# The last rows of a gathered sum and the finish behind it, shared out anew among four engines

## The edit

In block 1 the last twelve rows of the second table (slots 116 to 127) all go to VectorE, so TensorE's last row is slot 115. TensorE's sum is copied out of PSUM by ScalarE, multiplied by the gate and added to X by GpSimd, while VectorE still works on its rows. VectorE's own sum is then multiplied and added in two halves of 1024 columns; ScalarE sums the squares of the first half, VectorE those of the second. The final product and the store go by halves as well. Block 0 keeps the old order.

```diff
+LAST_ROWS = 12
...
 def by_tensor(q):
 
-    return (q // SLOTS) % 2 == 1 and q % SHARE == SHARE - 1
+    return (q // SLOTS) % 2 == 1 and q % SHARE == SHARE - 1 and q < 2 * NB * SLOTS - LAST_ROWS
+
+
+def tensor_slots(b):
+
+    return [s for s in range(SLOTS) if by_tensor((2 * b + 1) * SLOTS + s)]
...
-            for b in range(NB):
-                sp.wait_ge(sem("out_ready"), b + 1)
-                sp.dma_start(out.rearrange("o (b p) d -> p (o b) d", p=P)[:, b, :], X[:, b, :]).then_inc(sem("out_stored"), 16)
-            sp.wait_ge(sem("out_stored"), 16 * NB)
+            for n, (b, w) in enumerate(((0, slice(0, D)), (1, slice(0, D // 2)), (1, slice(D // 2, D)))):
+                sp.wait_ge(sem("out_ready"), n + 1)
+                sp.dma_start(out.rearrange("o (b p) d -> p (o b) d", p=P)[:, b, w], X[:, b, w]).then_inc(sem("out_stored"), 16)
+            sp.wait_ge(sem("out_stored"), 16 * 3)
+
+        POOL_MADE = 2 + sum(by_pool(q) for q in range(SLOTS))
...
+            pool.wait_ge(sem("sum_kept"), 1)
+            pool.tensor_tensor(gated_v[:, 1, :], gated_v[:, 1, :], gb2[:, :], ALU.mult).then_inc(sem("pool_made"), 1)
+            pool.wait_ge(sem("pool_made"), POOL_MADE + 1)
+            pool.tensor_tensor(X[:, NB - 1, :], X[:, NB - 1, :], gated_v[:, 1, :], ALU.add).then_inc(sem("pool_made"), 1)
...
-                for s in range(SHARE - 1, SLOTS, SHARE):
+                mine = tensor_slots(b)
+                for s in mine:
...
-                        mm = pe.matmul(bank[c], diag[:, n % 2, :], row(q)[:, c * CW:(c + 1) * CW], start=s == SHARE - 1,
-                                       stop=s == SLOTS - 1)
+                        mm = pe.matmul(bank[c], diag[:, n % 2, :], row(q)[:, c * CW:(c + 1) * CW], start=s == mine[0],
+                                       stop=s == mine[-1])
...
-                for s in range(SHARE - 1, SLOTS, SHARE):
+                for s in tensor_slots(b):
...
             diagonals(1)
+            act.wait_ge(split_used, NCH + sum(len(tensor_slots(b)) for b in range(NB)))
+            act.activation(gated_v[:, 1, :], xn_ps, ACT.Copy).then_inc(sem("sum_kept"), 1)
+            act.wait_ge(sem("sum_kept"), 1)
+            act.wait_ge(sem("pool_made"), POOL_MADE + 2)
+            act.wait_ge(acc_free_dve, Q_WQ + OUT_TILES + 4)
+            act.activation(gated_v[:, 1, 0:D // 2], X[:, NB - 1, 0:D // 2], ACT.Square,
+                           accum_out=ss_part[:, NB - 1, 0:1]).then_inc(sem("ss_ready"), 1)
             root(1)
...
-                dve.wait_ge(sem("row_used"), consumed((2 * b + 1) * SLOTS + SLOTS - 2))
+                dve.wait_ge(sem("row_used"), sum(user(p) == "vector" for p in range(2 * (b + 1) * SLOTS)))
+                if b == NB - 1:
+                    return
                 dve.wait_ge(split_used, NCH + (b + 1) * (SLOTS // SHARE))
...
+            def last():
+                b = NB - 1
+                dve.wait_ge(sem("pool_made"), POOL_MADE + 2)
+                halves = [slice(j * D // 2, (j + 1) * D // 2) for j in range(2)]
+                for w in halves:
+                    link(dve.tensor_tensor(gated_v[:, 0, w], v_ps[:, w], gb2[:, w], ALU.mult))
+                    link(dve.tensor_tensor(X[:, b, w], X[:, b, w], gated_v[:, 0, w], ALU.add))
+                    if w is halves[0]:
+                        dve.sem_inc(acc_free_dve, 1)
+                w = halves[1]
+                link(dve.tensor_tensor_reduce(gated_v[:, 0, w], X[:, b, w], X[:, b, w], 1.0, 0.0, ALU.mult, ALU.add, ss[:, b:b + 1]))
+                dve.wait_ge(sem("ss_ready"), 6 + OUT_TILES)
+                link(dve.tensor_tensor(ss[:, b:b + 1], ss[:, b:b + 1], ss_part[:, b, 0:1], ALU.add))
+                dve.tensor_scalar(ms[:, b:b + 1], ss[:, b:b + 1], 1.0 / D, EPS, ALU.mult, ALU.add).then_inc(sem("ms_ready"), 1)
+                dve.wait_ge(sem("rms_ready"), NORMS + b + 1)
+                link(dve.reciprocal(rinv[:, b:b + 1], rms[:, b:b + 1]))
+                for w in halves:
+                    dve.scalar_tensor_tensor(X[:, b, w], X[:, b, w], rinv[:, b:b + 1], nfin[:, w], ALU.mult, ALU.mult).then_inc(
+                        sem("out_ready"), 1)
...
             second_table(1, iter(()))
-            for _ in finish(1):
-                pass
+            last()
```

## What the kernel has to compute

```python
    def block(args):
        xb, eb, gb = args
        a = jnp.einsum('nd,nhkd->nhk', xb, jnp.take(u_tab, eb, axis=0))
        w = (gb * jax.nn.gelu(a.astype(jnp.float32))).astype(xb.dtype)
        return jnp.einsum('nhk,nhkd->nd', w, jnp.take(v_tab, eb, axis=0))
...
        x_lat = x_lat + m_lat[5] * peer_ffn(hf, peer_wq[l], peer_keys[l], peer_u[l], peer_v[l])
...
    return rmsnorm_2(x_lat, norm_final)

def rmsnorm_2(x, g):
    xf = x.astype(jnp.float32)
    y = xf * lax.rsqrt(jnp.mean(xf * xf, axis=-1, keepdims=True) + EPS)
    return (y * g.astype(jnp.float32)).astype(x.dtype)
```

## The kernel as it stood

| | us |
|---|---|
| median of three runs | 3109.11 |
| lowest and highest | 3108.65 to 3114.5 |
| the profiled execution's own time | 3117.71 |
| its span in the trace | 3116.0 |
| VectorE busy | 2473.3 (79%) |
| TensorE busy | 2133.8 (68%) |
| GpSimd busy | 633.4 (20%) |
| ScalarE busy | 867.2 (28%) |

### Its profile

One profiled execution on the slowest core, in us unless ns is written; L12 is line 12 of the kernel. 1 busy time (PEld: TensorE's weight loads), 2 busy tenths in 40 slices (PEclk: granted clock), 3 DMA queues, 4 the chain that ended last, 5 costly groups with the idle time before them and its releaser, 6 DMA issues.

```text
span 3116.0 us, 24696 instructions
## 1 busy us (share of the span) xinstructions
PE 2133.8 (68%) x8580; PEld 1599.1 (51%) x8580; DVE 2473.3 (79%) x2631; ACT 867.2 (28%) x899; POOL 633.4 (20%) x651
## 2 busy tenths in 40 slices
PE   8999999999999999999978930003565300016564
PEld 7888878888888878888757720001222100002221
DVE  6675679999899876647465689989998799987776
ACT  5545443333334366345234411100000000000000
POOL 0000000000000000000000156743333343333331
PEclk9999999999999999999989965556767655557876
DMA  6454768889888944445324499999999999999995
GB/s 230 177 197 176 297 246 325 331 334 347 327 326 325 354 185 175 149 152 182 115 108 162 153 374 422 422 422 422 422 422 421 422 422 422 422 422 421 422 422 246
DMA packets 133191, 959.57 MB, mean 308 GB/s; under 512 B 14833, under 2 KB 15153, under 8 KB 16881
## 3 DMA queue, kind: packets, MB, share of 16 engines
q0 software_dynamic: 89824, 650.98, 51.3%
q1 hardware_dynamic: 43136, 306.44, 26.7%
q10 hardware_dynamic: 144, 1.05, 0.1%
HBM read 956.27 MB, written 2.13 MB: 308 GB/s over the span
## 4 chain that ended last, share of the span: by engine, by line
PE 57%; DMA 25%; DVE 13%; issue 2%; ACT 1%; POOL 0%; POOLq 0%; SPq 0%; DVEq 0%; ACTq 0%
DMA rows_g<-in_v_tab_dram,idx 17%; PE bank L610 16%; PE bank L611 16%; PE bank L614 16%; DVE rows_g L2435 9%; DMA rows_g<-in_u_tab_dram,idx 7%; PE bank L1084 4%; DMA raw<-in_wstream_dram 1%; PE bank L893 1%; PE bank L642 1%; DVE WL L1628 0%; PE bank L650 0%; PE bank L1029 0%; PE bank L842 0%; POOL rows_g L591 0%
## 5 line engine op out<-in xcount | busy, mean ns | idle before, releaser
L1084 PE MATMUL bank<-rows_g,diag 128*128 128x512 f32 x512 | 372.1, 895 | 905.2 <-DVE bank L2458 643.2
L1628 DVE TENSOR_TENSOR WL<-raw,WH 128x2048 fp32r<-128x2048 f32 x288 | 659.4, 2291 | 295.4 <-ACT WH L1098 288.6
L610 PE MATMUL bank<-WH,UH 128*128 128x512 f32 x1952 | 773.4, 396 | 12.3 <-DVE WL L1628 4.3
L611 PE MATMUL bank<-WL,UH 128*128 128x512 f32 x1952 | 764.9, 392 | 0.0
L614 PE MATMUL bank<-WH,UL 128*128 128x512 f32 x1952 | 764.8, 392 | 0.0
L1098 ACT ACTIVATE WH<-raw 128x2048 fp32r<-128x2048 f32 x288 | 551.8, 1918 | 720.0 <-DMA raw<-in_wstream_dram 702.6
L1084 PEld LDWEIGHTS bank<-rows_g,diag 128*128 128x128 f32 x512 | 142.5, 292 | 1134.2 <-issue 491.4
L2435 DVE CUSTOM_DVE_ANT_0 rows_g<-rows_g,bank 128x2048 f32<-128x2048 f32 x241 | 542.9, 2285 | 26.9 <-DMA rows_g<-in_u_tab_dram,idx 24.1
L2458 DVE SCALAR_TENSOR_TENSOR bank<-rows_g,gate_w,bank 128x2048 f32<-128x2048 f32 x190 | 447.5, 2355 | 122.5 <-DMA rows_g<-in_v_tab_dram,idx 103.6
L610 PEld LDWEIGHTS bank<-WH,UH 128*128 128x128 f32 x1952 | 370.1, 190 | 91.2 <-issue 10.4
L614 PEld LDWEIGHTS bank<-WH,UL 128*128 128x128 f32 x1952 | 369.7, 189 | 78.1
(11 more groups left out here) (373 smaller groups left out, 1543.8 us busy)
## 6 DMA issues: line engine op xcount, KB each, us to landing
raw<-in_wstream_dram SPq DMA_DIRECT2D x288, 1024.0 KB, 4.8
ada_w<-in_ada_dram POOLq DMA_DIRECT2D x96, 1024.0 KB, 7.5
rows_g<-in_u_tab_dram,idx POOLq DMA_INDIRECT x256, 21.4
rows_g<-in_v_tab_dram,idx POOLq DMA_INDIRECT x256, 25.7
X<-in_x_dram SPq DMA_DIRECT2D x4, 512.0 KB, 9.3
c_row<-in_c_rows_dram POOLq DMA_DIRECT2D x1, 2048.0 KB, 9.7
ctx_x<-in_ctx_dram POOLq DMA_DIRECT2D x1, 2048.0 KB, 10.2
gb<-mod_rows POOLq DMA_DIRECT2D x2, 1024.0 KB, 5.9
```

The costliest lines, as they stand in the source:

```text
L610: pe.matmul(o, ah[:, k0 + k, t], wh[:, w], start=first and k == 0, stop=False)
L611: mm = pe.matmul(o, ah[:, k0 + k, t], wl[:, w], start=False, stop=al is None and last and k == nk - 1)
L1084: mm = pe.matmul(bank[c], diag[:, n % 2, :], row(q)[:, c * CW:(c + 1) * CW], start=s == SHARE - 1, stop=s == SLOTS - 1)
L1628: dve.tensor_tensor(WL[:, n % SLOTS_W, :], raw[:, n % SLOTS_W, :], WH[:, n % SLOTS_W, :].bitcast(F32), ALU.subtract).then_inc(lo_ready, 1)
```

## A guess before measuring

Gathers of the second table were taken to set the pace, with VectorE waiting for data. Gains of 4.0 + 4.3 + 0.9 - 0.2 + 1.0 summed to 10.0 us (0.32%); predicted 3099.5 us, range 3095 to 3105.

## Measured

The kernel needs nearly the same time, 0.29% less.

| | before | after |
|---|---|---|
| median of twelve runs each, us | 3110.29 | 3100.58 |
| lowest and highest, us | 3107.15 to 3117.34 | 3098.14 to 3105.91 |
| span of the profiled execution, us | 3116.0 | 3102.8 |
| last landing to the end of the span, us | 25.58 | 15.21 |

The ratio after to before is 0.9971, 95% interval [0.9964, 0.9978]: 0.29% faster, 9.0 us with an interval of 6.8 to 11.2. The forecast was 3099.5.

A forecast was written before the change was run, and what follows sets the result against it.

The forecast's parts named there:

- The last row on VectorE: End of the second table: VectorE takes the last row itself instead of idling 6.65 us for TensorE's; gain 4.0 us.
- Two passes off the path: Behind the last landing: two of four 2.3 us passes leave the path, the others go by halves; gain 4.3 us.
- The halves and the store: Finish: square sum on one half gains 0.9 us, last product by halves costs 0.2, smaller last store piece gains 1.0.
- GpSimd holding VectorE up: Beside GpSimd's two passes: VectorE's row products held for both, 9 us would come back, for 3108; no separate chance given.
- the gathers did not stay quite as they were: Second table's gathers: claimed to stay as they are, because the last twelve buffers aren't loaded again; no gain or loss counted.

## Review

### Why the prediction was right, and which term it had wrong

**The main cause.** The kernel got faster because the stretch from the landing of the last gathered row to the end of the program became 10.37 us shorter, 25.58 to 15.21 us in the two profiles. By medians the gain is 9.7 us (3110.29 to 3100.58), by the ratio 9.0 us with an interval of 6.8 to 11.2; 3099.5 had been forecast. That the median came within 1.1 us of the forecast is partly luck: the interval alone is 4.4 us wide, the stretch gained 0.37 us more than the forecast sum of 10.0, and a loss of 1.0 us ahead of it had not been forecast at all. Nor does the sum give 3099.5: 3109.11 less 10.0 is 3099.1.

**The last row on VectorE: right.** It was argued that VectorE waits for the gathers and can take the last row in place of TensorE, whose 6.4 us it had to wait for. The 2.43 us a row from which this was argued are a third of a merged row of the timeline, pauses included; one row product takes 2.354 to 2.358 us, against a landing every 2.47, so there was more room than was thought. From the landing to VectorE's first product the time fell from 6.53 to 2.39 us. With the twelve rows moved and nothing else changed, the stretch was 21.44 us, 4.14 less than before.

**Two passes off the path: right, and only together with the rows.** It was argued that TensorE's sum would be complete so early that ScalarE's copy and GpSimd's two slow passes fit in before the last landing. GpSimd ended at 3074.21 and the last row landed at 3087.59. With this way for TensorE's sum added to the twelve moved rows, and no halves, the stretch fell from 21.44 to 16.61 us, by 4.83. GpSimd needs 4.51 us for a pass over 2048 columns that VectorE does in 2.29, so the exchange pays only in time that is waited out anyway: with TensorE keeping its rows to the end and all else as changed, VectorE sat 18.01 us waiting for GpSimd, the stretch was 30.78 us, and the kernel took 3114.21 us against 3109.46 for the kernel before, measured beside it (ratio 1.0014 [1.0004, 1.0024]).

**The halves and the store: right in kind, small.** Squares, final product and store had been forecast at 1.7 us together (0.9 - 0.2 + 1.0); in the two timelines these steps give 1.96 (0.87 - 0.13 + 1.22). With the halves alone taken out of the change the stretch was 16.61 us against 15.21, so the halves are worth 1.40. They are worth less than 1.96 because product and sum in halves take 5.16 us and over the full width 4.65: some 0.5 us in starts and one gap, which the forecast had counted with the two passes. The largest part is that the last store piece is half as large: from its issue to the end 3.07 us instead of 4.29. The Trainium skill (DMA: Bandwidth & Descriptors, "Anatomy of one DMA") fits a transfer on GpSimd's path as a constant of about 2.0 us plus its bytes at 436 GB/s; carried over to these stores of SyncE, that is by estimate 4.4 us for 1 MB and 3.2 for half of it. The trace has 3.9 and 2.7 from issue to landing, so the difference of 1.2 agrees and the level lies half a microsecond lower.

**GpSimd holding VectorE up: the rival did not come.** The strongest way to no gain had been that GpSimd's passes stop VectorE's row products, as a small VectorE pass, usually 0.18 us, had taken 2.00 us beside one of GpSimd's passes in an earlier stage. Beside the two passes VectorE's row products took 2354 to 2356 ns, as in all other places (2354 to 2358). The Trainium skill (SBUF — State Buffer, "Who interferes with whom") says that a VectorE instruction with at most one input from SBUF, outside the two-port modes, doesn't contend with GpSimd; the row products read one row from SBUF (and one weight for each token) and the sum from PSUM, and this trace agrees. The sums that do read two inputs from SBUF start when GpSimd is done.

**What was wrong: the gathers did not stay quite as they were.** It was said that the last landing would not move, because the last twelve buffers aren't loaded again. In truth it came 1.0 us later. From the start of the matmuls of slot 115, TensorE's last row in the change, to the last landing passed 29.73 and 29.70 us in the two profiled kernels in which TensorE has the last row (the kernel before, and the change with TensorE keeping its rows), and 30.69, 30.67 and 30.69 in the three in which VectorE has the last twelve (the change, the rows alone, the change without the halves). The last gather's issue is not the cause (it lies 6.7 to 7.1 us after that start in both kinds); from issue to landing it took 22.95 and 22.62 against 23.63, 23.52 and 23.75. GpSimd's and ScalarE's new work is not the cause either, since one of the three kernels has none of it.

What the traces show is a fetch of instructions among the last packets of the rows. The view of the DMA engines for the last 5 us ahead of the landing, in forty slices of 0.125 us, with the queues; first the kernel before:

```profile
DMA  0100101010010100101001010010100101000000
q0 software_dynamic: 16, 0.11, 5.5%
```

Then the kernel after:

```profile
DMA  0101001010010100101001040000000101000000
q0 software_dynamic: 13, 0.09, 5.1%
q14 instruction: 1, 0.01, 0.4%
```

By the trace's records of single packets, the row packets of 8 KB follow one another here, 0.31 us each. In the kernel after an instruction fetch of 8 KB starts 2.37 us ahead of the landing, and the row packet behind it takes 0.97 us: from the start of the fetch to the start of the packet behind that one pass 1.27 us, where a row packet alone takes 0.31, so 0.96 us are lost. The two other kernels with VectorE's twelve rows have the same fetch 2.38 us ahead of the landing; in the kernel before it comes 7.59 us behind the landing, and 18.95 where TensorE keeps its rows. In all five it starts 1.06 us after VectorE began an instruction, and with 3351 to 3353 records of VectorE begun, so it seems to go with VectorE's place in its program: three rows more on VectorE bring that place ahead of the last landing. Why the packet behind the fetch takes three times as long stays open. Counted from the start of slot 115 the gain is 10.37 - 0.96 = 9.41 us, which is nearer to the measured 9.0.

### What to carry to other kernels

Where a program ends on a stream of transfers, count from the last landing: give the last pieces to the engine that turns one around soonest, even at the price of more work for it, and finish every other partial result early enough that its slow way to the output lies inside the wait. An engine half as fast is a good place for a pass only with that head start, so move the cut-off and the pass together. When the effect is of the size of the scatter from stages ahead, measure the stretch behind the last common event in each profile and not only the spans, and look for instruction fetches among the last packets: one of 8 KB came with a loss of 1.0 us here.

### What the runs showed of the hardware that was not expected

The last microseconds of the gathers run nearly empty. The view of the DMA engines of the kernel before, from 3076 to 3096 us in forty slices of 0.5 us (first the mean busy tenths of the 16 engines, then GB/s):

```profile
DMA  9999998653111111100000000000000000000000
GB/s 426 426 426 410 426 426 360 262 229 164 66 82 49 66 49 49 66 33 33 33 16 33 33 16 33 16 33 16 0 0 0 0 0 0 0 0 0 0 0 0
```

From 3079 us the rate falls, and from 3081 to the last landing at 3090.42 the engines are busy under two tenths on average, later under one: about 0.87 MB (the sum of the 22 slices from 3079 times 0.5 us) take 11.4 us, where at the 426 GB/s of the slices ahead they would take 2.0 (an estimate). Yet the last rows still land one by one, 2.5 us apart. The records of single packets fit one engine that is behind: in the last 4.8 us ahead of the landing one row packet of 8 KB follows another, 0.31 us each, which is 26 GB/s, one sixteenth of 426. By estimate eight of a row's 128 packets fall to each of 16 engines, and 8 x 0.31 is 2.5 us, the pace of the landings. So the last rows seem to wait for one late engine and not for the bandwidth of all. The kernel after shows the same fall. Which engine it is the records don't tell, and nothing was tried against it. The Trainium skill (DMA: Bandwidth & Descriptors, "Latency and other measured facts") tells of two of the sixteen engines that are usually slower in traces; no run here shows whether it is one of these. By the estimate above some 9 us (11.4 less 2.0) lie there.
